# First quad's second expert pair in fp16 products, with its weights split in the second and third head

## The chip, the cores and the metric

The kernel runs on one core of a Trainium2 chip. The metric is the time of one execution on the device, in microseconds. TensorE (PE) multiplies matrices, its weight loads are shown apart (PEld); VectorE (DVE), ScalarE (ACT) and GpSimd (POOL) do the rest, and the sync engine (SP) issues the DMAs.

## The reference

Two layers, each a mixer and a mixture of experts, on 272 tokens (16 learned ones and 256 of the input) of 1024 channels.

```python
def hier_moe(h, w_group, b_group, w_router, b_router, w_gate, w_up, w_down):
    t = h.reshape(-1, D)
    gl = (t @ w_group).astype(f32) + b_group.astype(f32)
    gp = jax.nn.softmax(gl, axis=-1)
    g_val, g_idx = lax.top_k(gp, 1)                      # one of 4 groups
    ...
    top_v, top_i = lax.top_k(el_sel, TOP_K)              # two of its 4 experts
    w = jax.nn.softmax(top_v, axis=-1) * g_val
    ...
    hid = jax.nn.silu(jnp.einsum('nd,edf->nef', t, w_gate)) * jnp.einsum('nd,edf->nef', t, w_up)
    hid = hid * gate.astype(hid.dtype)[:, :, None]
    y = jnp.einsum('nef,efd->nd', hid, w_down)
```

The mixer of a layer is a chunked mLSTM of 4 heads beside a short gated convolution, both from one input projection, with one output projection behind them. A final RMS norm ends it. All inputs are fp32.

## The kernel before

**Dense part.** Per layer there are 64 tiles of 128 output columns: 4 heads of 14 (Q, K, two V, two GM, two CX, two CC, two CB, two GC) and 8 of the output projection. A tile's weights are 128x1024 fp32, loaded by SP into a ring of 7 slots `raw`. ScalarE writes the high fp16 half `w_hi` (`hi_dense`), VectorE the low half `w_lo` (`lo_dense`), and TensorE makes three fp16 products per block of k (high by high, high by low, low by high), 24 matmuls a tile (`three`). The engines run the same loop over head `h` and tile `i`: ScalarE in `head` is three tiles ahead with its high half, VectorE two. TensorE may start a tile when its low half is there and when the bank of the tile two before has been read: so the first V tile of a head (`i` = 2) waits for `qkv_ready`, the evacuation of that head's Q by VectorE. The end of a head on VectorE is a chain: at `i` = 13 the low part of the next head's second tile, two products L1600, `sig_c` L1605, the sigmoid on ScalarE, four combining ops, the next low part, Q's evacuation L1473. Below, "tile 14" and "tile 15" of a head are Q and K of the next one.

**MoE part.** The 16 experts are done in 4 quads of two pairs. The tokens of each expert are gathered into 64 slots by matmuls with one-hot rows `pick`; the gathered x of a quad is `xg` (8 blocks k, 4 experts of 64 slots). Pair `p`'s gate/up weights are 8 tiles in `m_raw`, its down weights 4. `gate_up(p, kp)` handles two blocks k of two experts in fp32: four matmuls, each two records of the trace. For pair 1 in quads 0 to 2 the last kp is done by `gate_up_parts` instead, in three fp16 products; for this ScalarE splits two weight tiles (`split_gu`, high half in `raw`) and the gathered x of the last two blocks, and VectorE makes the low parts (L1776, L1781). Down weights are split by `split_down` on both engines, high half L953, low half L1281. TensorE's order in a quad: gate/up of pair 0, of pair 1, turn the hidden rows, half of the next quad's gather, down 0, down 1, the other half of the gather, `turn_slots`, `combine`. In the first quad `turn_slots` stands between kp 1 and kp 2 of pair 0 and needs the gates from the routing (`gate_q`), which VectorE computes behind ScalarE's Exp L1111.

**Loads.** SP issues all loads in one order written out by hand, each behind the semaphore that frees its place. What is late in this order is late for all behind it.

## Time and profile before

| | us |
|---|---|
| median of 3 runs | 652.11 (651.55 to 652.24) |
| profiled execution, its own time | 651.97 |
| span of its trace | 650.2 |
| TensorE busy | 639.7 (98%) |
| VectorE busy | 486.5 (75%) |
| ScalarE busy | 360.2 (55%) |
| dense heads 2 to 4 of layer 0 | about 43 each |
| quads 2 and 3 of layer 0 | about 28 each |

The granted clock of TensorE is at its full 2.4 GHz level in nearly all stages (0.97 to 1.00 of it). A row of the timeline gives start and length of a group of like instructions in a row, and in square brackets the idle time ahead of it with what ended it. A matmul's row lasts longer than the distance to the next one, since matmuls are pipelined; the distance of starts is what it costs.

### The profile page before, as it was taken

Reading aid. Unit: us, or ns where it says so; the run is one execution under the profiler, and the core shown is the slowest. Engines: PE = TensorE matmul, PEld = TensorE weight load, DVE = VectorE, ACT = ScalarE, POOL = GpSimd, SP = SyncE. Lnnn points to the kernel's source line nnn. Section 1 sums busy time; section 2 is a strip of 40 time slices with the busy share of each in tenths; the row PEclk is TensorE's granted clock in tenths of the full one; section 3 lists DMA queues with packets and bytes.
Section 4 is the critical chain, followed back from the end, with each engine's and each line's share of the span. In section 5 each row is a group of like instructions: output and inputs, shape, how many; then the busy total and the mean of one; then the engine's idle time right before and its main releaser. Section 6 shows DMA issues by size and latency. Waiting matters only on the chain.

```text
span 650.2 us, 13076 instructions
## 1 busy us (share of the span) xinstructions
PE 639.7 (98%) x5194; PEld 471.4 (73%) x5194; DVE 486.5 (75%) x900; ACT 360.2 (55%) x632; POOL 90.1 (14%) x123
## 2 busy tenths in 40 slices
PE   9999999999999999999999999999999999999995
PEld 7788888888887745546368888888888884544633
DVE  7978677587584698796698775876858658879667
ACT  7765443643372576566395646444554448657634
POOL 4240120220203000000022402113011200000001
PEclk9999999999999999999999999999999999999999
DMA  8649839667451199999963498494864508999971
GB/s 325 218 162 342 309 125 403 213 221 267 130 173 55 30 395 410 408 409 409 394 235 106 154 355 325 167 414 166 320 228 151 178 0 328 409 409 408 409 302 67
DMA packets 48402, 171.15 MB, mean 263 GB/s; under 512 B 5457, under 2 KB 6737, under 8 KB 48337
## 3 DMA queue, kind: packets, MB, share of 16 engines
q1 hardware_dynamic: 48336, 170.26, 70.1%
q8 instruction: 43, 0.70, 0.4%
q14 instruction: 23, 0.18, 0.1%
HBM read 169.19 MB, written 1.05 MB: 262 GB/s over the span
## 4 chain that ended last, share of the span: by engine, by line
PE 93%; DVE 5%; ACT 1%; issue 0%; DVEq 0%; POOL 0%; ACTq 0%; POOLq 0%
PE acc L1848 18%; PE acc L1850 17%; PE acc L1849 17%; PE acc L2123 14%; PE num L1941 4%; PE acc L2100 3%; PE num L2100 2%; PE b_s L2028 2%; PE b_t L2028 2%; PE num L1848 1%; PE acc L1887 1%; PE num L1849 1%; PE num L1850 1%; PE b_s L2241 1%; PE acc L2136 1%; PE num L2232 1%
## 5 line engine op out<-in xcount | busy, mean ns | idle before, releaser
L1848 PE MATMUL acc<-x_parts,w_hi 128*128 128x272 f16 (+2 forms) x856 | 236.8, 277 | 0.3 <-ACT sig_m L932 0.3
L1850 PE MATMUL acc<-x_parts,w_lo 128*128 128x272 f16 (+2 forms) x856 | 236.6, 276 | 0.0
L1849 PE MATMUL acc<-x_parts,w_hi 128*128 128x272 f16 (+2 forms) x856 | 236.6, 276 | 0.0
L1213 DVE SCALAR_TENSOR_TENSOR w_lo<-raw,w_hi 128x1024 f16<-128x1024 f32 x124 | 151.9, 1229 | 28.3 <-ACT w_hi L865 28.0
L865 ACT ACTIVATE w_hi<-raw 128x1024 f16<-128x1024 f32 x124 | 126.5, 1049 | 38.8 <-DMA raw<-dense_w 38.7
L2123 PE MATMUL acc<-m_raw,x_parts 128*64 128x512 f32 x440 | 97.4, 595 | 0.0
L1848 PEld LDWEIGHTS acc<-x_parts,w_hi 128*128 128x128 f16 x856 | 83.7, 98 | 15.5 <-issue 1.3
L1850 PEld LDWEIGHTS acc<-x_parts,w_lo 128*128 128x128 f16 x856 | 83.7, 98 | 13.1
L1849 PEld LDWEIGHTS acc<-x_parts,w_hi 128*128 128x128 f16 x856 | 83.8, 98 | 13.0
L2123 PEld LDWEIGHTS acc<-m_raw,x_parts 128*64 128x64 f32 x440 | 30.7, 137 | 58.5 <-issue 58.3
L808 POOL TENSOR_TENSOR norm_buf<-norm_buf 128x272 f32<-128x272 f32 (+1 forms) x12 | 10.0, 831 | 246.4 <-ACT norm_buf L885 245.1
L820 POOL TENSOR_TENSOR sig_m<-sig_m,rstd 128x272 f32<-128x272 f32 (+1 forms) x16 | 17.4, 1086 | 173.7 <-ACT sig_m L932 173.7
L1281 DVE SCALAR_TENSOR_TENSOR raw<-raw,norm_buf 128x1024 f16<-128x1024 f32 x32 | 38.2, 1218 | 1.2 <-ACT norm_buf L953 1.1
L1281 DVE SCALAR_TENSOR_TENSOR w_lo<-m_raw,w_hi 128x1024 f16<-128x1024 f32 x32 | 37.0, 1217 | 0.0
L923 ACT ACTIVATE v_flat<-num,stat 128x256 f32<-128x256 f32 x20 | 8.2, 472 | 51.8 <-DVE stat L1593 51.8
L1848 PE MATMUL acc<-y_hi,w_hi 128*128 128x272 f16 (+1 forms) x128 | 35.3, 276 | 0.0
L1850 PE MATMUL acc<-y_hi,w_lo 128*128 128x272 f16 (+1 forms) x128 | 35.3, 276 | 0.0
L1849 PE MATMUL acc<-y_lo,w_hi 128*128 128x272 f16 (+1 forms) x128 | 35.3, 276 | 0.0
L1377 DVE TENSOR_TENSOR h_t<-num,h_t 128x256 f32<-128x256 f32 (+1 forms) x59 | 24.8, 431 | 10.6 <-PE num L1941 10.0
L953 ACT ACTIVATE norm_buf<-raw 128x1024 f16<-128x1024 f32 x32 | 31.9, 1057 | 1.0 <-DMA raw<-moe_w 1.0
L953 ACT ACTIVATE w_hi<-m_raw 128x1024 f16<-128x1024 f32 x32 | 31.3, 1068 | 0.8 <-issue 0.8
L1551 DVE SCALAR_TENSOR_TENSOR u<-acc,scratch 128x272 f32<-128x272 f32 (+1 forms) x16 | 6.9, 430 | 30.8 <-PE acc L1850 30.8
(343 smaller groups left out, 1040.1 us busy)
## 6 DMA issues: line engine op xcount, KB each, us to landing
m_raw<-moe_w SPq DMA_DIRECT2D x154, 512.0 KB, 11.7
raw<-dense_w SPq DMA_DIRECT2D x124, 512.0 KB, 5.0
raw<-moe_w SPq DMA_DIRECT2D x38, 512.0 KB, 13.6
m_raw<-dense_w SPq DMA_DIRECT2D x3, 512.0 KB, 15.0
h_t<-h_in SPq DMA_DIRECT2D x4, 272.0 KB, 4.0
out_t<-norm_buf SPq DMA_DIRECT2D x3, 256.0 KB, 2.7
raw<-dense_w SPq DMA_DIRECT2D x2, 256.0 KB, 5.3
prm_all<-params SPq DMA_DIRECT2D x2, 146.5 KB, 4.2
```

The lines of the kernel that those rows point to most:

```text
L865: act.activation(w_at(l, n)[0], raw_at(l, n), ACT.Copy, scale=W_SCALE).then_inc(hi_done, 1)
L953: act.activation(down_hi[p][:, i, :], down_slot(p, i), ACT.Copy, scale=W_SCALE)\
L1213: dve.scalar_tensor_tensor(lo, raw_at(l, n), W_SCALE, hi, ALU.mult, ALU.subtract).then_inc(lo_done, 1)
L1281: dve.scalar_tensor_tensor(down_lo[p][:, i, :], down_slot(p, i), W_SCALE, down_hi[p][:, i, :], ALU.mult, ALU.subtract).then_inc(down_split, 1)
L1377: return dve.tensor_tensor(h_t[:, m, cols], sum_bank(qd, m)[:, cols], h_t[:, m, cols], ALU.add)
L1848: pe.matmul(dst, hi, rhi, start=first, stop=False)
L1849: pe.matmul(dst, hi, rlo, start=False, stop=False)
L1850: return pe.matmul(dst, lo, rhi, start=False, stop=last)
L1941: mm = pe.matmul(sum_bank(qd, m)[:, cols], part[:, p, m * P:(m + 1) * P], back[:, p, cols], start=(p == 0 and part is ys_hi), stop=(p == 1 ...
L2028: mm = pe.matmul(bank[:, k % 2 * 4 * SLOTS:(k % 2 + 1) * 4 * SLOTS], part[:, t, k * P:(k + 1) * P], pick[:, t, :], start=(i == 0), stop=(i ...
L2100: mm = pe.matmul(y_ps(p, dh)[rows, :], hid_part[:, p, f, rows], w[:, f * 2 + e, dh * 512:(dh + 1) * 512], start=(f == 0 and part == 0), st ...
L2123: mm = pe.matmul(acc[p][e * SLOTS:(e + 1) * SLOTS, :], xg[:, k, at:at + SLOTS], tile(p, kp * 2 + e)[:, k % 2 * 512:(k % 2 + 1) * 512], sta ...
```

## The change

In both layers, for quad 0:

- All four kp of pair 1 are done by `gate_up_parts`, so all 8 weight tiles and all 8 blocks of x are split.
- The weight tiles are split in heads 1 and 2, four in each: ScalarE writes the high half to a place that later holds down weights (`first_tile_high`, at `i` = 0, 1, 2), VectorE writes the low half into the tile itself (`first_tile_low`, at `i` = 7), ScalarE moves the high half into the other half of the tile (`move_first_high`, two at `i` = 10 and two at 11).
- x is split in two sides: side 0 ahead of the Exp on ScalarE and ahead of the steps behind the Exp on VectorE; side 1 between the second and third down split of pair 0.
- `turn_slots` of quad 0 waits for the low parts of side 0.
- SP loads pair 1's gate/up tiles at head 0, pair 0's at head 1, and quad 0's first down tiles behind the last dense load. In quad 1 of layer 0 all eight gate/up tiles of pair 0 go ahead of the down tiles (in layer 1 they did already).
- In `combine` of a last quad the first product of pair m = 4 stands ahead of the wait for the last y (layer 0 only: in layer 1 the range is empty).

```diff
@@ SP
                     if h == 0:
+                        load_gu(l, 0, 1)
+                    if h == 1:
                         load_gu(l, 0, 0)
-                    if h == 1:
-                        load_gu(l, 0, 1)
-                    if h == 2:
-                        load_down(l, 0, 0)
                 load_dense(l, DENSE - 1)
+                sp.wait_ge(first_moved, (l + 1) * GU_TILES)
+                load_down(l, 0, 0)
                 load_down(l, 0, 1)
                 for q in range(1, QUADS):
-                    ahead = GU_TILES // 2 if l + 1 < DEPTH or q > 1 else GU_TILES
+                    ahead = GU_TILES // 2 if q > 1 else GU_TILES
@@ ScalarE
+FIRST_HEADS = (HEADS - 3, HEADS - 2)
+FIRST_HIGH = {0: [0], 1: [1], 2: [2, 3]}
+FIRST_LOW = CX0 + 1
+FIRST_MOVE = {CB0: [0, 1], CB0 + 1: [2, 3]}
...
                     if h or i > 2:
                         hi_dense(l, h * PER_HEAD + i + 3)
+                    if h in FIRST_HEADS:
+                        mine = FIRST_HEADS.index(h) * GU_TILES // 2
+                        for j in FIRST_HIGH.get(i, []):
+                            first_tile_high(l, mine + j)
+                        for j in FIRST_MOVE.get(i, []):
+                            move_first_high(l, mine + j)
...
+            def first_tile_high(l, i):
+
+                act.wait_ge(*gu_landing(l, 0, 1, i))
+                act.activation(first_high(i), gu_tile(l, 0, 1, i), ACT.Copy, scale=GU_SCALE).then_inc(gu_hi_ready, 1)
+
+            def move_first_high(l, i):
+
+                act.wait_ge(gu_split, l * SPLIT_STEPS + i + 1)
+                act.activation(first_parts(l, i)[0], first_high(i), ACT.Copy).then_inc(first_moved, 1)
...
-                take_gathered(l, l * QUADS, 0, early_ps)
+                take_first(l, 0)
+                take_first_parts(l, 0)
                 act.wait_ge(exp_in_ready, l + 1)
                 act.activation(small[:, 8:13, :], small[:, 0:5, :], ACT.Exp).then_inc(exp_ready, 1)
                 act.preload_act_table(ACT.Sigmoid)
-                take_gathered(l, l * QUADS, 1, [num[:, 0, :], num[:, 1, :]])
+                take_first(l, 1)
...
                             for i in range(DOWN):
                                 split_down(qd, 0, i)
-                            for e in range(2 if q + 1 < QUADS else 0):
+                                if q == 0 and i == 1:
+                                    take_first_parts(l, 1)
+                            for e in range(2 if 0 < q < QUADS - 1 else 0):
                                 split_gu(qd, e)
@@ VectorE
+            def first_tile_low(l, i):
+
+                dve.wait_ge(gu_hi_ready, l * HIGH_STEPS + i + 1)
+                dve.scalar_tensor_tensor(first_parts(l, i)[1], gu_tile(l, 0, 1, i), GU_SCALE, first_high(i), ALU.mult,
+                                         ALU.subtract).then_inc(gu_split, 1)
...
+                        if i == FIRST_LOW and h in FIRST_HEADS:
+                            for j in range(GU_TILES // 2):
+                                first_tile_low(l, FIRST_HEADS.index(h) * GU_TILES // 2 + j)
...
+                first_x_low(l, 0)
                 dve.wait_ge(exp_ready, l + 1)
...
                     for i in range(DOWN):
                         split_down(qd, 0, i)
-                    if q + 1 < QUADS:
-                        turn = l * (QUADS - 1) + q
+                        if q == 0 and i == 1:
+                            first_x_low(l, 1)
+                    if 0 < q < QUADS - 1:
@@ TensorE
+                early = range(half, ahead - 1)
+                for m in early:
+                    combine_pair(qd, m, 0)
                 pe.wait_ge(ys_lo_ready, (qd + 1) * 4)
...
-            def gate_up_parts(qd):
+            def gate_up_parts(qd, kp):
...
+                if q == 0:
+                    pe.wait_ge(first_moved, (l + 1) * GU_TILES)
+                pe.wait_ge(gu_split, l * SPLIT_STEPS + GU_TILES + KT + 4 * q)
...
-                                pe.wait_ge(xg_ready, l * QUADS * KP + KP // 2)
+                                pe.wait_ge(gu_split, l * SPLIT_STEPS + GU_TILES + KT // 2)
                                 turn_slots(l * QUADS)
...
-                            if p == 1 and kp == KP - 1 and q + 1 < QUADS:
-                                gate_up_parts(qd).then_inc(gu_done, 1)
+                            if p == 1 and (q == 0 or kp == KP - 1 and q + 1 < QUADS):
+                                gate_up_parts(qd, kp).then_inc(gu_done, 1)
```

The order of instructions below has the line numbers of each kernel: what is L865 before is L883 after (high half of a dense tile), L923 is L947 (scaling by the head's statistics), L940 is L964, L944 is L968 (sigmoids). L1028 is the move.

ScalarE at the end of head 1 of layer 0, tiles `i` = 9 to 13, before:

```order
L940 ACTIVATE sig_m<-sig_m 128x272 [waits gm_scaled] x2
L865 ACTIVATE w_hi<-raw 128x1024 [waits tiles_done,raw_landed5]
L923 ACTIVATE v_flat<-num,stat 128x256 [waits f_ready]
L923 ACTIVATE v_flat<-num,stat 128x256 x2
L865 ACTIVATE w_hi<-raw 128x1024 [waits tiles_done,raw_landed6]
L865 ACTIVATE w_hi<-raw 128x1024 [waits tiles_done,raw_landed0]
L944 ACTIVATE sig_c<-sig_c 128x272 [waits gc_read]
L865 ACTIVATE w_hi<-raw 128x1024 [waits tiles_done,raw_landed1]
```

The same place after:

```order
L964 ACTIVATE sig_m<-sig_m 128x272 [waits gm_scaled] x2
L883 ACTIVATE w_hi<-raw 128x1024 [waits tiles_done,raw_landed5]
L1028 ACTIVATE m_raw<-m_raw 128x1024 [waits gu_split] x2
L947 ACTIVATE v_flat<-num,stat 128x256 [waits f_ready]
L947 ACTIVATE v_flat<-num,stat 128x256 x2
L883 ACTIVATE w_hi<-raw 128x1024 [waits tiles_done,raw_landed6]
L1028 ACTIVATE m_raw<-m_raw 128x1024 [waits gu_split] x2
L883 ACTIVATE w_hi<-raw 128x1024 [waits tiles_done,raw_landed0]
L968 ACTIVATE sig_c<-sig_c 128x272 [waits gc_read]
L883 ACTIVATE w_hi<-raw 128x1024 [waits tiles_done,raw_landed1]
```

Two moves stand ahead of the scaling, two between the high halves of tiles 14 and 15.

VectorE in quad 0 of layer 0, from the slot gates to pair 0's gating, before:

```order
L1342 COPY v_flat<-misc 128x544
L1281 SCALAR_TENSOR_TENSOR w_lo<-m_raw,w_hi 128x1024 [waits down_hi_ready,slot_gate_ready]
L1281 SCALAR_TENSOR_TENSOR w_lo<-m_raw,w_hi 128x1024 [waits down_hi_ready] x3
L1776 SCALAR_TENSOR_TENSOR x_parts<-num,gain_parts,x_parts 128x128 [waits xg_ready]
L1776 SCALAR_TENSOR_TENSOR x_parts<-num,gain_parts,x_parts 128x128
L1781 SCALAR_TENSOR_TENSOR m_raw<-m_raw,raw 128x1024 [waits gu_hi_ready] x2
L1346 SCALAR_TENSOR_TENSOR sig_m<-acc,slot_gate,sig_m 128x256 [waits sg_ready]
```

The same place after (L1396 is the copy, L1335 the down split, L1415 the low x part, L1400 the gating):

```order
L1396 COPY v_flat<-misc 128x544
L1335 SCALAR_TENSOR_TENSOR w_lo<-m_raw,w_hi 128x1024 [waits down_hi_ready,slot_gate_ready]
L1335 SCALAR_TENSOR_TENSOR w_lo<-m_raw,w_hi 128x1024 [waits down_hi_ready]
L1415 SCALAR_TENSOR_TENSOR x_parts<-num,gain_parts,x_parts 128x128 [waits gu_hi_ready]
L1415 SCALAR_TENSOR_TENSOR x_parts<-num,gain_parts,x_parts 128x128 x3
L1335 SCALAR_TENSOR_TENSOR w_lo<-m_raw,w_hi 128x1024 [waits down_hi_ready] x2
L1400 SCALAR_TENSOR_TENSOR sig_m<-acc,slot_gate,sig_m 128x256 [waits sg_ready]
```

The low x parts went from behind four down splits to behind two, and from two to four; the two weight splits are gone from here.

TensorE in the same quad, from kp 3 of pair 0 to the hidden rows, before (L2123 fp32, L2136 fp16 products):

```order
L2123 MATMUL acc<-m_raw,x_parts 64x512 [waits gu_landed0_7,gu_landed0_6,xg_ready]
L2123 MATMUL acc<-m_raw,x_parts 64x512 x3
L2123 MATMUL acc<-m_raw,x_parts 64x512 [waits gu_landed1_1,gu_landed1_0]
L2123 MATMUL acc<-m_raw,x_parts 64x512 x3
L2123 MATMUL acc<-m_raw,x_parts 64x512 [waits gu_landed1_3,gu_landed1_2]
L2123 MATMUL acc<-m_raw,x_parts 64x512 x3
L2123 MATMUL acc<-m_raw,x_parts 64x512 [waits gu_landed1_5,gu_landed1_4]
L2123 MATMUL acc<-m_raw,x_parts 64x512 x3
L2136 MATMUL acc<-raw,x_parts 64x512 [waits gu_split]
```

And after (L2204 fp32, L2221 fp16 products):

```order
L2204 MATMUL acc<-m_raw,x_parts 64x512 [waits gu_landed0_7,gu_landed0_6,xg_ready]
L2204 MATMUL acc<-m_raw,x_parts 64x512 x3
L2221 MATMUL acc<-m_raw,x_parts 64x512 [waits gu_split,first_moved]
L2221 MATMUL acc<-m_raw,x_parts 64x512 x11
L2221 MATMUL acc<-m_raw,x_parts 64x512 [waits gu_split,first_moved]
L2221 MATMUL acc<-m_raw,x_parts 64x512 x11
```

Pair 1 waits for `gu_split` with its first step, not with its fourth.

## Rows read from the trace of the kernel before

**Rows 1.** Page, part 4: the chain that ended last, by engine

```profile
PE 93%; DVE 5%; ACT 1%; issue 0%; DVEq 0%; POOL 0%; ACTq 0%; POOLq 0%
```

**Rows 2.** The chain, quad 1 of layer 0: start us, us, what, records

```profile
251.90 12.17 PE acc L2123 x56
264.07 1.29 PE acc L2136 x12
```

**Rows 3.** Timeline, quad 0 of layer 0: start us, us, instructions [idle before]

```profile
226.87 8.80 PE L2123 MATMUL acc<-m_raw,x_parts 128*64 128x512 f32 x40
...
227.72 4.62 DVE L1281 SCALAR_TENSOR_TENSOR w_lo<-m_raw,w_hi 128x1024 f16<-128x1024 f32 x4
...
242.17 0.42 DVE L1355 TENSOR_TENSOR scratch<-num,scratch 128x256 f16<-128x256 f32 x1
```

**Rows 4.** Groups by line and form, 219 to 236 us: count, busy us, mean ns, idle

```profile
L976 ACT ACTIVATE x_parts<-num,gain_parts 128x128 f16<-128x128 f32 x2 | 0.6, 389 | 0.0
...
L1776 DVE SCALAR_TENSOR_TENSOR x_parts<-num,gain_parts,x_parts 128x128 f16<-128x128 f32 x2 | 0.6, 340 | 0.0
```

**Rows 5.** Timeline, gather, Exp and quad 0 of layer 1

```profile
532.95 0.84 ACT L972 ACTIVATE x_parts<-acc,prm_all 128x256 f32<-128x256 f32 x2 [2.74 <-PE acc L2307]
...
534.39 0.23 ACT L1111 ACTIVATE small<-small 128x15 f32<-128x15 f32 x1
...
536.47 0.18 DVE L1307 TENSOR_TENSOR gate_q<-gate_n,gate_q 128x12 f16<-128x12 f32 x1
...
538.55 0.26 PE L2067 MATMUL misc<-gate_q,scratch 128*128 128x6 f16 x4
...
538.98 8.80 PE L2123 MATMUL acc<-m_raw,x_parts 128*64 128x512 f32 x40
...
539.82 4.62 DVE L1281 SCALAR_TENSOR_TENSOR w_lo<-m_raw,w_hi 128x1024 f16<-128x1024 f32 x4
```

**Rows 6.** Timeline, VectorE at tiles 9 and 10 of head 1, layer 1

```profile
401.13 1.23 DVE L1213 SCALAR_TENSOR_TENSOR w_lo<-raw,w_hi 128x1024 f16<-128x1024 f32 x1 [0.91 <-ACT w_hi L865]
406.70 0.43 DVE L1551 SCALAR_TENSOR_TENSOR u<-acc,scratch 128x258 f32<-128x258 f32 x1 [4.35 <-PE acc L1850]
```

**Rows 7.** Timeline, ScalarE, VectorE and TensorE from head 1 to 2, layer 0

```profile
93.81 2.01 ACT L865 ACTIVATE w_hi<-raw 128x1024 f16<-128x1024 f32 x2
...
96.39 1.22 DVE L1213 SCALAR_TENSOR_TENSOR w_lo<-raw,w_hi 128x1024 f16<-128x1024 f32 x1
...
97.52 0.49 DVE L1600 SCALAR_TENSOR_TENSOR scratch<-b_s,prm_all,sig_m 128x272 f32<-128x272 f32 x1
...
97.93 0.49 DVE L1600 SCALAR_TENSOR_TENSOR scratch<-b_t,prm_all,sig_m 128x272 f32<-128x272 f32 x1
...
99.36 0.44 DVE L1605 SCALAR_TENSOR_TENSOR sig_c<-acc,rstd 128x272 f32<-128x272 f32 x1 [0.94 <-PE acc L1850]
...
100.18 3.88 ACT L865 ACTIVATE w_hi<-raw 128x1024 f16<-128x1024 f32 x4
...
104.08 0.43 DVE L1473 SCALAR_TENSOR_TENSOR norm_buf<-acc,rstd 128x272 f32<-128x272 f32 x1
...
104.72 0.28 PE L1848 MATMUL acc<-x_parts,w_hi 128*128 128x272 f16 x1
```

**Rows 8.** Timeline, the same place in layer 1

```profile
415.14 2.00 ACT L865 ACTIVATE w_hi<-raw 128x1024 f16<-128x1024 f32 x2
...
417.71 1.22 DVE L1213 SCALAR_TENSOR_TENSOR w_lo<-raw,w_hi 128x1024 f16<-128x1024 f32 x1
...
420.33 0.42 DVE L1605 SCALAR_TENSOR_TENSOR sig_c<-acc,rstd 128x256 f32<-128x256 f32 x1 [0.62 <-PE acc L1850]
...
424.89 0.42 DVE L1473 SCALAR_TENSOR_TENSOR norm_buf<-acc,rstd 128x256 f32<-128x256 f32 x1
...
425.53 0.28 PE L1848 MATMUL acc<-x_parts,w_hi 128*128 128x272 f16 x1
```

**Rows 9.** Timeline, TensorE in the combine of layer 0's last quad

```profile
329.85 0.29 PE L1941 MATMUL num<-v_flat,y_hi 128*128 128x272 f16 x1 [0.46 <-DVE y_lo L1372]
```

More of the change, by code:

```diff
@@ L461, in build @@
         gu_split = sem("gu_split")
+        first_moved = sem("first_moved")
         down_done = sem("down_done")
@@ L974, in take_gathered, with take_first, take_first_parts @@
                     if parts:
-                        for j in range(2):
-                            ins = act.activation(x_pair(0, j), pair_ps(qd, j), ACT.Copy, scale=gain_parts[:, l, j:j + 1])
+                        for k in (KT - 2, KT - 1):
+                            ins = act.activation(x_pair(0, k), pair_ps(qd, k), ACT.Copy, scale=gain_parts[:, l, k:k + 1])
                     ins.then_inc(xg_ready, 1)
+            def take_first(l, side):
+                for kp in (2 * side, 2 * side + 1):
+                    act.wait_ge(gathered, l * QUADS * KP + kp + 1)
+                    bank = [*early_ps, num[:, 0, :], num[:, 1, :]][kp]
+                    for j in range(2):
+                        k = 2 * kp + j
+                        ins = act.activation(xg[:, k, 0:2 * SLOTS], bank[:, j * 4 * SLOTS:j * 4 * SLOTS + 2 * SLOTS],
+                                             ACT.Copy, scale=prm(l, C_FFN + k, C_FFN + k + 1))
+                    ins.then_inc(xg_ready, 1)
+            def take_first_parts(l, side):
+                for k in range(side * KT // 2, (side + 1) * KT // 2):
+                    ins = act.activation(x_pair(0, k), pair_ps(l * QUADS, k), ACT.Copy, scale=gain_parts[:, l, k:k + 1])
+                ins.then_inc(gu_hi_ready, 1)
+            def first_tile_high(l, i):
[4 more added lines that the diff above has]
+                act.activation(first_parts(l, i)[0], first_high(i), ACT.Copy).then_inc(first_moved, 1)
             def split_gu(qd, e):
@@ L2001, in combine @@
                         pe.wait_ge(h_added, qd * KT + m - ahead + 1)
-                    combine_pair(qd, m, 0)
+                    if m not in early:
+                        combine_pair(qd, m, 0)
                     combine_pair(qd, m, 1).then_inc(combined, 1)
@@ L2126, in gate_up @@
                 return mm
-            def gate_up_parts(qd):
+            def gate_up_parts(qd, kp):
                 l, q = divmod(qd, QUADS)
-                pe.wait_ge(gu_split, (l * (QUADS - 1) + q + 1) * 4)
+                if q == 0:
+                    pe.wait_ge(first_moved, (l + 1) * GU_TILES)
+                pe.wait_ge(gu_split, l * SPLIT_STEPS + GU_TILES + KT + 4 * q)
+                parts = [first_parts(l, kp * 2 + e) if q == 0 else gu_parts(l, q, e) for e in range(2)]
                 products = [(0, 0), (1, 0), (0, 1)]
                 for j in range(2):
-                    for x, w in products:
+                    k = 2 * kp + j
+                    for i, (x, w) in enumerate(products):
                         for e in range(2):
                             mm = pe.matmul(acc[1][e * SLOTS:(e + 1) * SLOTS, :],
-                                           x_pair(x, j)[:, e * SLOTS:(e + 1) * SLOTS],
-                                           gu_parts(l, q, e)[w][:, j * 512:(j + 1) * 512],
-                                           start=False, stop=(j == 1 and w == 1))
+                                           x_pair(x, k)[:, e * SLOTS:(e + 1) * SLOTS],
+                                           parts[e][w][:, j * 512:(j + 1) * 512],
+                                           start=(k == 0 and i == 0), stop=(k == KT - 1 and i == 2))
                 return mm
```

38 lines of the change are left out of this document (27 added, 11 removed).

## The prediction

> **What bounds the kernel now.** The chain of work that ended last is read first: TensorE has 93% of it and VectorE 5% [rows 1]. TensorE is busy without a gap in nearly every stage, so the time moves by what TensorE no longer has to do, and by any new moment in which it waits. Two kinds of places count: the first quad of each MoE stage, where work is taken off TensorE, and the dense heads, where ScalarE and VectorE get the work that this needs. There the timeline tells how long before TensorE wants something the other engine has it ready; the margin is what a longer chain may use up.
>
> **1. What TensorE saves.** The second quad of layer 0 does seven fp32 steps (a step is one kp: two k blocks, two experts) in 12.17 us, 56 records, so 1.74 us a step, and the one step in fp16 products in 1.29 us [rows 2]. In the first quad of either layer three more steps of the second pair go from 1.74 to 1.29: 3 x 0.45 = 1.35 us, 2.7 us in both layers, if their inputs are there.
>
> **2. They are not all there.** The second pair's steps start, in before, two fp32 steps after the slot matmuls: 226.87 + 3.48 = 230.35 in layer 0 [rows 3]. After the change every one of them waits for all x parts, and the low parts of k 4 to 7 are made on VectorE behind two of the four down splits. The first split starts at 227.72 and four take 4.62 us; a split of 1024 columns lasts 1.22, so the spacing is (4.62 - 1.22) / 3 = 1.135, and two end their turn at 229.99. A low x part of 128 columns lasts 340 ns, and two take 0.60, so the spacing is 0.26 [rows 4]: four are done at 229.99 + 0.78 + 0.34 = 231.11, and TensorE goes on at about 231.16, a wait of 0.81. Four fp16 steps later it is at 236.32. Before it was at 226.87 + 5 x 1.74 + 1.29 = 236.86. So 0.5 of the 1.35 us is left. Layer 1 is the same with its own times: the splits start at 539.82, the parts are ready at 543.26, TensorE ends at 548.42 in place of 538.98 + 8.70 + 1.29 = 548.97 [rows 5]: 0.55 less. What is late next: sigmoid, silu, gate product and the subtraction L1355 of pair 1 follow from the end of these steps, and TensorE's second down projection waits for that subtraction (in layer 0 it ends at 242.59) [rows 3]. That chain moves up by the same 0.5, and TensorE's own work between (gather, first down) moves up by more, since the slot placing that it waited for loses the 2 weight splits ahead of it. So the gain that comes through is 0.5 us a layer, **1.0 us** in all. The two weight splits that leave this place on each engine, and the two down splits that now stand ahead of the x parts, cost nothing further: VectorE gets through its four down splits and four low parts at about 233.4, and ScalarE is free before the first sigmoid.
>
> **3. The routing chain.** Ahead of the Exp ScalarE now has four gathered activations of 128 columns and four high parts where it had four of 256, and VectorE has four low parts ahead of the steps that lead to the slot matmul. An activation of 128 columns lasts 389 ns, two take 0.6, so the spacing is about 0.25 [rows 4]. Layer 1: from 532.95 eight of them, with the second bank ready in time, end at 535.09 instead of an Exp at 534.39; four low parts later VectorE goes on 1.5 us later than before, the gate parts that ended at 536.65 end at 538.17, and the slot matmul starts at 538.55 [rows 5]. 0.4 us of cover is left; in layer 0 a little more. I charge nothing. It costs from the moment at which these ops run longer than their spacing here.
>
> **4. The splits in the heads.** Per layer ScalarE gets 8 weight splits and 8 moves of the high half, VectorE 8 low parts, spread over heads 1 and 2. On VectorE four low parts (4.5 us at the spacing 1.135) stand behind tile 9's low part. In layer 1 VectorE there waits 0.91 us and, after a 1.23 us op, 4.35 us for TensorE [rows 6]: 5.3 us, so the burst fits with 0.7 to spare, and in layer 0 with more. On ScalarE the four high parts fall in its long wait for the next dense load, the first two moves in the one for VectorE's head statistics. The other **two moves are the ones that reach TensorE**. They stand between the high parts of tiles 14 and 15. Two activations of 128x1024 f16 out of f32 back to back are 0.945 us apart (3.88 for four) [rows 7]; no row has one that reads f16, so I take this form for the moves. The high part of tile 15 then ends at 93.81 + 3 x 0.945 + 1.05 = 97.70, not 95.82. VectorE wanted it at 96.39 and gets it at 97.74. Behind it are the low part (1.13) and two products of 0.41 spacing, so that its sig_c product for tile 13 starts at 99.70 instead of 99.36 (there it waited for TensorE): 0.34 late. From there on no gap absorbs it: sigmoid, three combining ops, a low part, and the evacuation of tile Q, which ended at 104.51, end 0.34 later. TensorE's first matmul of the next V tile, which waits for that evacuation, stood at 104.72. With 0.05 from end to release it starts at 104.90: **0.18 us**. In layer 1 the tiles are shorter, and less is covered: the high part of tile 15 ends at 415.14 + 2.84 + 1.05 = 419.03, VectorE was ready at 417.71, the product starts at 421.0 instead of 420.33, and the evacuation that ended at 425.31 ends at 425.98, against a first matmul at 425.53 [rows 8]: **0.50 us**. The third head repeats the pattern with the same spacings. Sum: 2 x 0.18 + 2 x 0.50 = **1.36 us** of new waits. The bounds: nothing, if a move of f16 takes half (then 14's and 15's parts are 1.9 us apart and 0.34 vanishes in layer 0 and 0.67 is all but covered in layer 1), and 2.7 us (0.67 at each of the four places) if the margins at TensorE are not there. The nearer row is the f32 form, so I take 1.36.
>
> The Trainium skill, page "ScalarE: Activation LUTs", section "What ACT_TABLE_LOAD costs", says that an ACTIVATE costs the same per element in fp32 and bf16. It speaks against the cheap move; by it the sum stays at 1.36, and no row here has a 16-bit source on ScalarE.
>
> **5. Loads.** The same bytes are moved. The first pair's and second pair's first quad swap places, both long ahead of use. The down tiles of quad 0 now follow the last dense load, some 180 us into layer 0, 40 us ahead of their first use. The gate/up loads of quad 1 go in front of down loads that wait for the down splits: TensorE does not wait for a load in either order. Zero, and up to 0.5 us either way as a bound.
>
> **6. The early combine** (one pair of layer 0's last quad). TensorE waits there 0.46 us for VectorE's y_lo [rows 9], so two matmuls fit; but what follows is VectorE's alternation of additions and low parts, which they don't shorten. Zero.
>
> **Sum.** -1.0 + 1.36 = +0.36 us. The profiled execution took 651.97 us, 0.14 under the median of 652.11; 651.97 + 0.36 = 652.33, and on the median 652.47. I forecast **652.4 us**, no difference that can be told: a comparison of this kernel tells about 0.2%, 1.3 us.
>
> **Rivals.**
> A, the moves do not reach TensorE (a move is quicker, or the V tile is not held by Q's evacuation). For it: no row shows the move. Against: the margin in the rows is 0.2 us. Time: 652.11 - 1.0 = 651.1.
> B, the full saving. The second pair's x parts are in time and the heads give nothing back: 652.11 - 2.7 = 649.4. Against it stands the order on VectorE, which puts two splits ahead of four low parts. It would need low parts of nearly no time.
> C, slower by the routing chain. Place: the eight ScalarE and four VectorE ops between the gather and the slot matmul. If each ran at its full duration, 0.39 and 0.34 [rows 4], layer 1's gate parts would end at 538.17 + 8 x 0.14 + 4 x 0.08 = 539.6, 1.1 us behind the 538.55 of the matmul that waits for them; layer 0 about 0.4 behind; and the side-1 low parts 0.3 later in each layer. That adds 1.1 + 0.4 + 0.6 = 2.1: 654.5. It decides from 0.4 us of extra length in layer 1, and is told from no change from about 0.9 us.
> D, the change does not do what it says on the path: TensorE's steps stay as long as in fp32, since 12 fp16 matmuls with 12 weight loads of 64 columns replace 8 records. Against it: the 1.29 us step in the same kernel [rows 2]. Time 652.11 + 1.36 + 0.8 = 654.3.
>
> **How the numbers follow.** Forecast case 0.52 (651.6 to 653.3 by the bounds of the moves and the loads), A 0.20, B 0.07, C 0.13, D 0.02, and 0.06 for something in the heads that these rows don't show, slower. The range leaves out B and the far half of C and D: 650.7 to 654.1. Faster by over 0.2% (under 650.8): B and the lower edge of A, 0.15. Slower (over 653.4): C, D, the unseen and the upper edge of the forecast, 0.25. Within: 0.60.
>
> **What would show it.** Right: in the first quad the fp16 group has 96 matmuls more and takes 5.2 us for four steps, TensorE waits about 0.8 us before it for VectorE's x parts; ScalarE's moves last 1.05 us; in heads 2 and 3 TensorE waits 0.2 us (layer 0) and 0.5 us (layer 1) for the evacuation of Q. Wrong: the moves far under 1 us, no wait at the V tile, a wait ahead of the slot matmul, or VectorE late at the CC tile behind the burst. The forecast falls if any one of the waits comes out 1 us off.

## The result and the profile after

| | before | after |
|---|---|---|
| median, first comparison | 651.99 us (651.44 to 652.24, 7 runs) | 653.92 us (652.87 to 654.85, 7 runs) |
| ratio after to before, first comparison | | 1.003 (1.002 to 1.004) |
| the same on two other chips | | 1.0016 (1.0007 to 1.0025), 1.0015 (1.0006 to 1.0023) |
| profiled execution, own time | 651.97 | 652.87 |
| its span | 650.2 | 651.1 |
| TensorE busy | 639.7 | 637.7 |
| VectorE busy | 486.5 | 506.9 |
| ScalarE busy | 360.2 | 388.7 |

The change makes the kernel 0.15 to 0.3% slower: 1.9 us on the medians of the first comparison, 1.5 and 0.9 on the others (653.77 against 652.3, 653.07 against 652.14). The profiled execution is 0.9 us above before's; the stages and rows below are read from it. TensorE was relieved of 2.0 us of busy time, but its share of the chain fell from the 93% of [rows 1]. Parts 1 and 4 of the page:

```profile
PE 637.7 (98%) x5218; PEld 471.4 (72%) x5218; DVE 506.9 (78%) x924; ACT 388.7 (60%) x672; POOL 91.4 (14%) x123
...
PE 87%; DVE 7%; ACT 3%; issue 1%; DMA 1%; SPq 0%; DVEq 0%; ACTq 0%
```

To see where the time went, I cut both spans at the same two VectorE instructions: the start of `y_lo` at the end of a head (L1691 after) and of the copy that follows the slot gates of a quad (L1396 after). The table has the lengths of the stages between these cuts, in us. The columns "moves", "xparts" and "both_spread" are experiments told below. The last stage is reckoned from the span as it is rounded there, and is good to 0.05:

| stage | before | after | moves | xparts | both_spread |
|---|---|---|---|---|---|
| start to end of head 1 | 58.92 | 58.83 | 58.91 | 58.66 | 58.90 |
| heads 2 to 4, layer 0 | 130.13 | 130.48 | 130.13 | 130.48 | 130.14 |
| projection, routing | 38.32 | 38.57 | 39.70 | 38.57 | 38.57 |
| quad 0 | 25.30 | 24.97 | 24.97 | 24.04 | 24.04 |
| quads 1 and 2 | 57.24 | 57.24 | 57.24 | 57.24 | 57.23 |
| quad 3, head 1 of layer 1 | 72.25 | 72.26 | 72.24 | 72.60 | 72.62 |
| heads 2 to 4, layer 1 | 122.95 | 124.00 | 123.04 | 123.99 | 122.95 |
| projection, routing | 34.37 | 34.38 | 34.36 | 34.37 | 34.37 |
| quad 0 | 24.48 | 24.13 | 24.13 | 23.22 | 23.21 |
| quads 1 and 2 | 54.54 | 54.55 | 54.54 | 54.56 | 54.55 |
| quad 3 to the end | 31.70 | 31.69 | 31.74 | 32.17 | 32.52 |
| span | 650.2 | 651.1 | 651.0 | 649.9 | 649.1 |

(The 39.70 of "moves" is a stretch of lower clock in that execution, told at the end; it adds 1.1 us there and has nothing to do with the edit.)

After minus before: -0.09 + 0.35 + 0.25 - 0.33 + 0.01 + 1.05 + 0.01 - 0.35 + 0.01 - 0.01 = +0.90. So quad 0 gains 0.33 and 0.35, the heads lose 0.35 and 1.05, and the routing of layer 0 loses 0.25.

The timeline of the changed kernel in the routing, in quad 0 of both layers and around the V tiles of layer 1 (start us, length us, instructions, in brackets the idle time ahead), answering to [rows 3], [rows 5], [rows 6] and [rows 8]:

```profile
214.68 0.24 DVE L1750 SCALAR_TENSOR_TENSOR lg<-misc,rstd_tok,prm_all 128x20 f32<-128x20 f32 x1 [2.20 <-ACT rstd_tok L1155]
215.08 0.38 DVE L1750 SCALAR_TENSOR_TENSOR lg<-misc,rstd_tok,prm_all 128x20 f32<-128x20 f32 x2 [0.16 <-issue]
...
217.13 0.18 PE L2380 MATMUL misc<-sel,before 128*128 128x16 f16 x1 [0.35 <-DVE sel L1771]
...
226.32 0.18 DVE L1361 TENSOR_TENSOR gate_q<-gate_n,gate_q 128x12 f16<-128x12 f32 x1
226.79 0.31 PE L2148 MATMUL misc<-gate_q,scratch 128*128 128x6 f16 x6
227.38 3.65 PE L2204 MATMUL acc<-m_raw,x_parts 128*64 128x512 f32 x16
228.24 2.35 DVE L1335 SCALAR_TENSOR_TENSOR w_lo<-m_raw,w_hi 128x1024 f16<-128x1024 f32 x2
230.50 1.12 DVE L1415 SCALAR_TENSOR_TENSOR x_parts<-num,gain_parts,x_parts 128x128 f16<-128x128 f32 x4
231.77 5.37 PE L2221 MATMUL acc<-m_raw,x_parts 128*64 128x512 f16 x48 [0.74 <-DVE x_parts L1415]
237.07 0.44 PE L2168 MATMUL num<-ident,sig_c 128*128 128x128 f32 x2
...
399.83 5.70 DVE L1427 SCALAR_TENSOR_TENSOR m_raw<-m_raw 128x1024 f16<-128x1024 f32 x4
405.45 1.21 DVE L1267 SCALAR_TENSOR_TENSOR w_lo<-raw,w_hi 128x1024 f16<-128x1024 f32 x1
406.89 0.43 DVE L1626 SCALAR_TENSOR_TENSOR u<-acc,scratch 128x258 f32<-128x258 f32 x1 [0.23 <-PE acc L1927]
...
416.28 2.00 ACT L1028 ACTIVATE m_raw<-m_raw 128x1024 f16<-128x1024 f16 x2
418.17 1.05 ACT L883 ACTIVATE w_hi<-raw 128x1024 f16<-128x1024 f32 x1
419.26 1.23 DVE L1267 SCALAR_TENSOR_TENSOR w_lo<-raw,w_hi 128x1024 f16<-128x1024 f32 x1 [1.28 <-ACT w_hi L883]
421.19 0.41 DVE L1680 SCALAR_TENSOR_TENSOR sig_c<-acc,rstd 128x256 f32<-128x256 f32 x1
425.74 0.42 DVE L1545 SCALAR_TENSOR_TENSOR norm_buf<-acc,rstd 128x256 f32<-128x256 f32 x1
426.22 0.29 PE L1925 MATMUL acc<-x_parts,w_hi 128*128 128x272 f16 x1 [0.34 <-DVE norm_buf L1545]
467.73 0.29 PE L1925 MATMUL acc<-x_parts,w_hi 128*128 128x272 f16 x1 [0.34 <-DVE norm_buf L1545]
...
539.27 0.18 DVE L1361 TENSOR_TENSOR gate_q<-gate_n,gate_q 128x12 f16<-128x12 f32 x1
539.81 0.25 PE L2148 MATMUL misc<-gate_q,scratch 128*128 128x6 f16 x4
540.23 3.65 PE L2204 MATMUL acc<-m_raw,x_parts 128*64 128x512 f32 x16
544.61 5.37 PE L2221 MATMUL acc<-m_raw,x_parts 128*64 128x512 f16 x48 [0.72 <-DVE x_parts L1415]
549.91 0.44 PE L2168 MATMUL num<-ident,sig_c 128*128 128x128 f32 x2
```

What to see there. In quad 0 TensorE's two fp32 steps take 3.48 of distance (the 3.65 is a length), so that it would be free at 230.86, and it starts the fp16 group at 231.77: it stands for 0.91 us, of which the row shows 0.74 as idle since the length of a last matmul is counted as busy. The low parts end at 231.62. At the end of the head the chain is as forecast, instruction by instruction: two moves, then the high part of tile 15 at 418.17, the low part behind it, for which VectorE has waited 1.28, the `sig_c` product, Q's evacuation at 425.74, and TensorE waits. In the routing the gate parts end at 226.50 and 539.45 and the slot matmuls stand at 226.79 and 539.81: 0.29 and 0.36 of cover is left.

### The profile page after: what moved, and what is told of

It reads as the page before. It is cut to its first block, busy times and chain, and to the rows that moved or that the text cites. A ratio compares the mean times of both kernels' runs of the same rounds, so it can differ in the third digit from the quotient of the medians.

```text
span 651.1 us, 13187 instructions
## 1 busy us (share of the span) xinstructions
PE 637.7 (98%) x5218; PEld 471.4 (72%) x5218; DVE 506.9 (78%) x924; ACT 388.7 (60%) x672; POOL 91.4 (14%) x123
## 3 DMA queue, kind: packets, MB, share of 16 engines
HBM read 169.19 MB, written 1.05 MB: 261 GB/s over the span
## 4 chain that ended last, share of the span: by engine, by line
PE 87%; DVE 7%; ACT 3%; issue 1%; DMA 1%; SPq 0%; DVEq 0%; ACTq 0%
PE acc L1925 16%; PE acc L1926 16%; PE acc L1927 16%; PE acc L2204 13%; PE num L2018 4%; PE acc L2181 3%; PE acc L2221 2%; PE num L2181 2%; PE b_s L2109 2%; PE b_t L2109 2%; PE num L1925 1%; DVE raw L1335 1%; PE num L1926 1%; PE num L1927 1%; PE b_s L2326 1%
## 5 line engine op out<-in xcount | busy, mean ns | idle before, releaser
L883 ACT ACTIVATE w_hi<-raw 128x1024 f16<-128x1024 f32 x124 | 128.0, 1051 | 13.8 <-DMA raw<-dense_w 13.6
L2204 PE MATMUL acc<-m_raw,x_parts 128*64 128x512 f32 x392 | 87.0, 595 | 0.0
L2204 PEld LDWEIGHTS acc<-m_raw,x_parts 128*64 128x64 f32 x392 | 27.2, 137 | 51.7 <-issue 51.5
L838 POOL TENSOR_TENSOR sig_m<-sig_m,rstd 128x272 f32<-128x272 f32 (+1 forms) x16 | 14.8, 922 | 176.6 <-ACT sig_m L956 176.6
L1335 DVE SCALAR_TENSOR_TENSOR raw<-raw,norm_buf 128x1024 f16<-128x1024 f32 x32 | 38.2, 1219 | 1.2 <-ACT norm_buf L977 1.1
L1335 DVE SCALAR_TENSOR_TENSOR w_lo<-m_raw,w_hi 128x1024 f16<-128x1024 f32 x32 | 37.1, 1218 | 0.0
L947 ACT ACTIVATE v_flat<-num,stat 128x256 f32<-128x256 f32 x20 | 8.2, 472 | 44.2 <-DVE stat L1668 44.2
L2018 PE MATMUL num<-v_flat,y_hi 128*128 128x256 f16 (+1 forms) x118 | 27.2, 276 | 0.5 <-DVE y_lo L1444 0.5
```

Of the source, the lines that this page charges most:

```text
L883: act.activation(w_at(l, n)[0], raw_at(l, n), ACT.Copy, scale=W_SCALE).then_inc(hi_done, 1)
L1335: dve.scalar_tensor_tensor(down_lo[p][:, i, :], down_slot(p, i), W_SCALE, down_hi[p][:, i, :], ALU.mult, ALU.subtract).then_inc(down_split, 1)
L2018: mm = pe.matmul(sum_bank(qd, m)[:, cols], part[:, p, m * P:(m + 1) * P], back[:, p, cols], start=(p == 0 and part is ys_hi), stop=(p == 1 ...
L2204: mm = pe.matmul(acc[p][e * SLOTS:(e + 1) * SLOTS, :], xg[:, k, at:at + SLOTS], tile(p, kp * 2 + e)[:, k % 2 * 512:(k % 2 + 1) * 512], sta ...
```

## The experiments

Each edit is to the changed kernel unless it says otherwise. The kernels of one group ran on one chip with the kernel before between them.

**First group: the two suspected waits, one at a time and together.** The moves:

```diff
-FIRST_MOVE = {CB0: [0, 1], CB0 + 1: [2, 3]}
+FIRST_MOVE = {CB0: [0, 1, 2, 3]}
```

> The changed kernel with all four moves of a head at i = 10, none between the high parts of tiles 14 and 15. Theory 1 (the two moves at i = 11 hold up VectorE's chain to Q's evacuation, and TensorE waits for it: 0.18 us at each of two V tiles in layer 0 and 0.50 and 0.53 in layer 1): all four waits vanish, since ScalarE had 5.1 us of waiting left at i = 10 behind two moves and gets only 1.9 us more. The time falls by 1.4 us against the changed kernel. Theory 2 (what makes the head longer is VectorE's burst of four low parts, 5.7 us where I had 4.6): the waits stay and the time is unchanged. Either way I expect nothing in the MoE part to change.

Measured: 651.85 us (651.11 to 653.07), the changed kernel 653.77 beside it, ratio to before 0.9993 (0.9983 to 1.0002). In the table its heads take 130.13 and 123.04 us, 0.35 and 0.96 less than after and those of before within 0.1. ScalarE's rows in head 2 of layer 1:

```profile
408.37 3.90 ACT L1028 ACTIVATE m_raw<-m_raw 128x1024 f16<-128x1024 f16 x4
...
415.51 0.84 ACT L947 ACTIVATE v_flat<-num,stat 128x256 f32<-128x256 f32 x2 [3.24 <-DVE stat L1668]
```

Behind four moves ScalarE still waits 3.24 us. Theory 1 holds: the moves between tiles 14 and 15 cost 1.31 us, and VectorE's burst (the four low parts in a row) at most 0.09 in this profile. The medians differ by 1.9 us, more than the stages explain.

The x parts:

```diff
@@ ScalarE
                 take_first(l, 1)
+                take_first_parts(l, 1)
...
                                 split_down(qd, 0, i)
-                                if q == 0 and i == 1:
-                                    take_first_parts(l, 1)
@@ VectorE
+                    if q == 0:
+                        first_x_low(l, 1)
                     for i in range(DOWN):
                         split_down(qd, 0, i)
-                        if q == 0 and i == 1:
-                            first_x_low(l, 1)
```

> The changed kernel with the x parts of k 4 to 7 ahead of the first down split on both engines, not behind the second. Theory 1: the waits of 0.74 and 0.72 us ahead of the fp16 group vanish, the second down projection is not held by the later splits, and the time falls by 1.4 to 1.5 us. Rival: the splits, now 1.3 us later on both engines, hold the first down projection or the sigmoid of pair 0, and what was gained comes back as a wait further on; then the time is within 0.4 us of the changed kernel's.

Measured: 652.05 us (651.55 to 653.59), 1.7 under the changed kernel on this chip, ratio to before 0.9995 (0.9985 to 1.0005). Quad 0 takes 24.04 and 23.22 us, 0.93 and 0.91 less than after, which is the whole 0.91 read above and not only the 0.74 of the row. But 0.34 and 0.48 come back at the end of each layer, so that 1.02 of the 1.84 us stays in this profile. The rival was half right: something comes back further on, but it is not the down splits of quad 0 that hold it. Rows of the last quads of this kernel:

```profile
324.38 1.06 ACT L883 ACTIVATE m_raw<-m_raw 128x1024 f16<-128x1024 f32 x1 [0.24 <-DMA m_raw<-dense_w]
325.35 1.06 ACT L1211 ACTIVATE y_hi<-num 128x512 f16<-128x512 f32 x2
329.27 0.29 PE L2017 MATMUL num<-v_flat,y_hi 128*128 128x272 f16 x1 [0.79 <-DVE y_lo L1443]
...
628.05 1.06 ACT L977 ACTIVATE norm_buf<-raw 128x1024 f16<-128x1024 f32 x1 [0.77 <-DMA raw<-moe_w]
629.33 1.06 ACT L977 ACTIVATE norm_buf<-raw 128x1024 f16<-128x1024 f32 x1 [0.23 <-DMA raw<-moe_w]
```

In layer 0 ScalarE waits 0.24 us for a dense tile of the next layer and then makes `y_hi`, out of which VectorE makes `y_lo`; TensorE's wait for `y_lo` is 0.79, where it was 0.46 in [rows 9] and in the changed kernel. In the changed kernel ScalarE does not wait for that tile. In layer 1 ScalarE waits 0.77 us for a tile of the last down weights that the changed kernel doesn't wait for (there only the second of the two waits stands, 0.23 too). ScalarE comes to this place 1.68 us earlier than in the changed kernel, and the second tile lands only 0.83 us earlier. TensorE then waits 0.23 for `sig_c` and 0.26 for `scratch`, where it waited 0.16 for `scratch` alone: 0.33 of the 0.48. The rest is an idle time of TensorE ahead of the last products, 0.26 here, with nothing that it waited for. From 240 to 300 us the loads move 409 GB/s without a break in this kernel and in the changed one, so that they have little room to come earlier when TensorE is ahead.

Both edits together:

> Both edits together. They touch different stages, so the gains add: 2.9 us under the changed kernel, about 651.0 on the median and 1 us under the kernel before. If the changed kernel's median has a further loss that its profile did not show (the median stands 1.9 us above before's, the two profiled executions only 0.9 apart), that part stays.

Measured: 651.61 us (650.33 to 652.61), ratio to before 0.9981 (0.9971 to 0.9991): 2.2 under the changed kernel, where 2.9 was expected. Its profile shows the missing part in the last quads: TensorE's wait for `y_lo` is 0.80 again, at the end it waits 0.29 for `sig_c` and 0.26 for `scratch`, and the idle time with nothing waited for is 0.59.

The changed kernel once more:

> The changed kernel once more, for a second profile. The first profile was of its fastest execution, 1 us under its median. Theory 1: the extra lies in one stage of the heads, where VectorE's burst of low parts runs into its next tile in some executions; then a wait of TensorE for VectorE shows behind tile 9 of heads 2 and 3. Theory 2: it lies in many small differences of the granted clock; then the same rows have the same waits and the stages are longer in proportion. The median should come out at 653.9 within 0.5.

Measured: 653.77 us (652.85 to 654.74). Its profiled execution has a span of 652.9, 1.8 above the first one, and all head stages, quads and waits are the same to 0.02 us. The 1.8 lies in three places: 0.35 at the start, 1.1 in the routing of layer 0, where the granted clock falls (theory 2 names the clock, but it is one place and no proportion), and some 0.4 at the end, where TensorE shows 0.55 us idle with nothing that it waited for. This idle time belongs to the execution and not to an edit: the same kernel has none of it in its first profile. Theory 1 does not hold for this execution.

**Second group: the parts that I had set at zero, and the routing's cover.** The kernel with both edits again:

> The kernel with both edits once more (all moves at i = 10, the second side's x parts ahead of the down splits), for a second interval and a profile of another execution. Theory 1 (the gains of the two edits add, and part of them is given back in the last quad of each layer, where TensorE then waits for down weights that land no earlier): median 651.6, ratio to before 0.998 to 0.999, waits of 0.3 us for sig_c and 0.26 for scratch in layer 1's last quad. Theory 2 (nothing is given back; the tail stall of the first profile was this execution's own): those waits are there but the last stage is 0.5 us shorter than in the first profile.

Measured: 650.75 us (649.83 to 652.37), ratio 0.9979 (0.997 to 0.9988). The waits forecast by theory 1 are there (0.31 for `sig_c`, 0.26 for `scratch`, 0.80 for `y_lo`); the idle time without a cause is 0.45, and the last stage is 0.2 shorter than in the first profile and not 0.5, so theory 2 is out. In this execution something else shows, a wait of TensorE at tile 10 of head 2 in layer 1:

```profile
392.63 1.06 ACT L883 ACTIVATE w_hi<-raw 128x1024 f16<-128x1024 f32 x1 [4.39 <-DMA raw<-dense_w]
...
400.30 5.70 DVE L1426 SCALAR_TENSOR_TENSOR m_raw<-m_raw 128x1024 f16<-128x1024 f32 x4
...
414.80 0.27 PE L1924 MATMUL acc<-x_parts,w_hi 128*128 128x256 f16 x1 [0.72 <-DVE w_lo L1266]
```

The dense tile landed 10.9 us behind the cut at the end of head 1; in the other profiles of changed kernels this is 8.9 to 10.2. The kernel before has 10.3 there and loses nothing by it. Here VectorE comes late to its four low parts and has no room left behind them, and the heads of layer 1 take 1.0 us more than in the kernel before.

The routing, lengthened (to the kernel with both edits; `spare` is a new buffer):

```diff
+                dve.wait_ge(gu_hi_ready, l * HIGH_STEPS + GU_TILES + 1)
+                for k in range(KT // 2):
+                    dve.scalar_tensor_tensor(spare[:, k, :], pair_ps(l * QUADS, k), gain_parts[:, l, k:k + 1],
+                                             x_pair(0, k), ALU.mult, ALU.subtract)
                 first_x_low(l, 0)
                 dve.wait_ge(exp_ready, l + 1)
```

> The kernel with both edits, and on VectorE the four low parts of side 0 made twice (the first time to a spare place), ahead of the steps that lead to the slot matmul. Theory (the chain from Exp to the gates has 0.31 us of cover in layer 0 and 0.36 in layer 1, and costs in full beyond it): four more low parts are 1.06 us, so TensorE waits 0.75 and 0.70 us ahead of the slot matmul, and the time rises by 1.4 us against the kernel with both edits. Rival (VectorE has more slack there than its rows show, or what is lost is taken back in later quads whose weights TensorE waits for): under 0.5 us.

Measured: 651.98 us (651.2 to 653.77), 1.2 above the kernel with both edits. The slot matmul of each layer now waits:

```profile
227.49 0.29 PE L2152 MATMUL misc<-gate_q,scratch 128*128 128x6 f16 x6 [0.81 <-DVE gate_q L1361]
330.01 0.29 PE L2022 MATMUL num<-v_flat,y_hi 128*128 128x272 f16 x1 [0.68 <-DVE y_lo L1444]
539.51 0.24 PE L2152 MATMUL misc<-gate_q,scratch 128*128 128x6 f16 x4 [0.70 <-issue]
```

The third of these rows names nothing that was waited for, but the gate parts end 0.10 us ahead of it. The stages of routing are 0.85 and 0.75 us longer, 1.6 in all. At the ends of the layers 0.3 and 0.8 us less is spent than in the kernel with both edits (72.48 against 72.77, 31.70 against 32.5), 0.45 of the 0.8 being the idle time without a cause, which this profile has not. So the cover was 0.2 to 0.3 us, and the routing costs in full beyond it, less some 0.3 us a layer that the loads forgive. This shows the giving back from the other side.

The order of the loads alone, put into the kernel before:

```diff
                     if h == 0:
+                        load_gu(l, 0, 1)
+                    if h == 1:
                         load_gu(l, 0, 0)
-                    if h == 1:
-                        load_gu(l, 0, 1)
-                    if h == 2:
-                        load_down(l, 0, 0)
                 load_dense(l, DENSE - 1)
+                load_down(l, 0, 0)
```

(and the number of tiles ahead in quad 1 as in the change).

> The kernel before with the changed order of loads alone. Theory: zero within 0.2%, since TensorE waits for no load. Rival: part of the 0.6 us by which the changed kernel's median stands further above before's than its first profile did comes from here, through loads that are behind in the last quad; then the median rises by 0.3 to 0.7 us and a wait for moe_w shows on ScalarE.

Measured: 652.26 us against 652.07, ratio 1.0002 (0.9993 to 1.0011). No new wait. Zero, as expected.

The early combine alone, put into the kernel before:

```diff
+                early = range(half, ahead - 1)
+                for m in early:
+                    combine_pair(qd, m, 0)
                 pe.wait_ge(ys_lo_ready, (qd + 1) * 4)
...
-                    combine_pair(qd, m, 0)
+                    if m not in early:
+                        combine_pair(qd, m, 0)
```

> The kernel before with the early combine matmuls alone. Theory: zero; the 0.46 us wait of TensorE for y_lo moves behind the two matmuls and gets shorter by about 0.25, and layer 1 starts when VectorE's additions let it, no earlier. Rival: 0.2 us faster in layer 0, a quarter of what the comparison can tell.

Measured: 652.33 us against 652.07, ratio 1.0004 (0.9995 to 1.0013). Zero, but not by the reason that I gave: TensorE's wait stands at the same matmul and is 0.45 us. It is the wait for the third `y_lo` of four. The matmuls that the change moves stand eight further on, ahead of the wait for the fourth, where nothing is waited for.

**Third group: the burst.** One of a head's four low parts made at `i` = 4:

```diff
-                        if i == FIRST_LOW and h in FIRST_HEADS:
-                            for j in range(GU_TILES // 2):
+                        if h in FIRST_HEADS:
+                            for j in {GM0: [0], FIRST_LOW: [1, 2, 3]}.get(i, []):
```

> The changed kernel again, on the same chip as the two below, and a third profile. Its first profile was 0.9 us above before's, its medians 1.5 to 1.9. Theory (late landing and burst): in some executions a dense tile's weights land over 10.2 us behind the start of y_lo at the end of head 1 of layer 1, VectorE is late at its four low parts, which leave it 0.24 us, and TensorE waits up to 0.7 us at tile 10 of head 2. An execution near 653.5 shows such a wait, one near 652.9 doesn't. Rival: all executions have the same waits in the heads, and the difference lies in the start and in the last stage.

> The changed kernel with one of the four low parts of a head made at i = 4, where VectorE waits 0.4 to 2.3 us for ScalarE's next high part, and three at i = 7. Theory (late landing and burst): the three leave VectorE 1.4 us more room, late landings are covered, the median falls by 0.3 to 0.6 us against the changed kernel on this chip, and the slowest executions come down most. Rival: nothing changes within 0.2 us, since the burst never reached TensorE but in one execution of eleven.

> The same spreading in the kernel with both edits (four moves at i = 10, second side's x parts ahead of the down splits). Expected 2.5 to 3.0 us under the changed kernel on this chip, 1.2 to 1.6 us under the kernel before, ratio 0.998, with less spread over its executions than the 2.5 us of the kernel with both edits.

Measured: the changed kernel 653.07 us (652.64 to 654.73), with the spreading 653.19 (652.77 to 654.51), with both edits and the spreading **650.44 us** (649.65 to 651.79), ratio to before **0.997** (0.9961 to 0.998). Spreading alone did nothing here (the rival holds). On this chip the changed kernel's median is only 0.9 above before's, as its profile says (651.0 of span, the same waits as the first to 0.02 us). So the late landing with its wait has been seen in one profile of the ten of changed kernels, the one profiled execution of the changed kernel above 653.5 (654.74) does not show it, and that it raised the medians of the first two comparisons is not shown. With both edits the spreading goes with the best time measured, 1.7 us under before and 2.6 under the changed kernel; how much of it is the spreading's was not measured on one chip. In its stages nothing to speak of is left of the 1.40 us of the heads, quad 0 gains 1.26 and 1.27, the ends of the layers take 0.37 and 0.82 back (0.45 of the 0.82 idle with nothing waited for), the routing of layer 0 its 0.25.

## Why the prediction was right or wrong

The forecast was 652.4 us and no difference that can be told. The range held the time; the direction did not come out, since the first comparison has it slower by 0.2 to 0.4%. By the profiled executions +0.36 was forecast and +0.90 came. The median of 653.92 lies 0.2 under the upper end of the range, and its distance from before is twice what the profile accounts for: that the range held it owes something to luck.

1 and 2, quad 0. Forecast: 0.5 us a layer comes through. Came: 0.33 and 0.35. The mechanism was right (the low parts end at 231.62, 0.51 behind the forecast, which is just what the whole trace was late by then), but two terms were mis-sized: a fp16 step costs 1.32 to 1.33 us (5.30 over four) and not the 1.29 of the chain's row, and from the end of the low parts to TensorE's start it is 0.15 and not 0.05. That is 0.24 less than the 0.54 worked out for layer 0; before's own six steps took 10.03 and not 9.99, which gives 0.04 back. This **term of -1.0 is the largest miss in the sum**: it measured -0.68. The sign "96 matmuls more" was a slip of counting: the four fp16 steps have 48, which is 36 more than before in each first quad.

3, the routing chain. Right where I looked: the spacings held, layer 1's slot matmul kept 0.36 us of the 0.4, and the kernel with four more low parts shows that it costs beyond that. In layer 0, of which the prediction shows no row, the cover is 0.29 and not a little more than 0.4. Not forecast were 0.25 us in the routing of layer 0. VectorE stands for 0.16 us between the first two of the three logit scalings (L1750), with nothing that it waited for: their starts are 0.40 apart, where they are 0.15 in the kernel before. Its chain is later by this 0.25, and TensorE, which wants the selected rows at 217.13, waits 0.35 for them where it did not wait before. The pause is in all ten profiles with the changed instruction stream and in none of the three with the stream of before. That it comes from where the stream is fetched in pieces is a guess; it wasn't tried.

4, the heads. Forecast 0.18 twice and 0.50 twice, 1.36. Came 0.35 + 1.05 = 1.40, and the kernel without the two moves gives 1.31 of it back. A move lasts 1.06 us with a 16-bit source, where a high part lasts 1.04: rival A is out. The Trainium skill, page "ScalarE: Activation LUTs", section "What ACT_TABLE_LOAD costs", has an ACTIVATE cost the same per element in fp32 and bf16. The trace agrees, for an fp16 source (1.06 against 1.04). The burst of low parts was mis-sized: 5.70 us instead of 4.5, so that 0.23 of the forecast 0.7 spare was left.

5, the loads: zero, shown alone. But that TensorE "does not wait for a load in either order" hid the other thing that loads do here, which decided the edits later: what is saved in quad 0 meets them in the last quad.

6, the early combine: zero, shown alone, by a wrong reading of which `y_lo` [rows 9] waits for.

The rivals B, C and D did not come; what the routing of layer 0 lost came by the pause told under 3, and not by the longer operations that C named.

Sum: 0.32 of the 0.54 us between forecast and profile is the quad's term, 0.25 the routing's, 0.04 the heads', -0.09 the start. What stays open is the rest of the median: in the first comparison it is 1.9 us above before's and in the second 1.5, where the changed kernel's profiles have 0.9 to 1.0 outside of start, clock and tail. The fallen clock told below does not explain it: taking only the executions whose mean granted clock is above 0.995, the medians are 653.5 against 652.0 in the second comparison and 652.9 against 652.1 in the third. Three other places were seen in which executions differ, the start (58.66 to 59.18), the idle time ahead of the last products (0 to 0.59) and once the late landing (0.8 to 1.0); their shares in the medians were not measured.

## What to carry to other kernels

Work put into another engine's waiting time has to be placed by the chain that runs there, not by the sum of its gaps: the same eight moves cost 1.3 us between the high parts of two tiles that are wanted and next to nothing one tile earlier, where ScalarE has 5 us of waiting. When a saving is made early in a stage whose loads run at full rate, read the waits for loads at the end of that stage before counting it: here 0.3 us a layer of 0.9 was given back. And a wait in a row belongs to the matmul that it stands at: find in the program which step of the semaphore it is for before moving work in front of it.

## What had not been expected of the hardware

**VectorE and GpSimd hold each other up.** The four low parts have both sources in SBUF, as [rows 6]'s low part has. With two GpSimd operations that start in their course they take 5.69 us: the two low parts that start while a GpSimd operation runs last 1.75 each, the other two 1.21. In another head one GpSimd operation had been started before them; they take 4.61 us, and it is the GpSimd operation that stands. Rows of the kernel with both edits:

```profile
400.35 5.69 DVE L1426 SCALAR_TENSOR_TENSOR m_raw<-m_raw 128x1024 f16<-128x1024 f32 x4
400.95 1.21 POOL L845 TENSOR_TENSOR scratch<-scratch,rstd 128x258 f32<-128x258 f32 x1 [1.60 <-ACT scratch L956]
403.59 1.38 POOL L845 TENSOR_TENSOR scratch<-scratch,rstd 128x258 f32<-128x258 f32 x1 [1.43 <-ACT scratch L956]
...
439.29 8.52 POOL L838 TENSOR_TENSOR sig_m<-sig_m,rstd 128x256 f32<-128x256 f32 x1 [1.76 <-ACT sig_m L956]
441.47 4.61 DVE L1426 SCALAR_TENSOR_TENSOR m_raw<-m_raw 128x1024 f16<-128x1024 f32 x4
448.61 0.43 DVE L1625 SCALAR_TENSOR_TENSOR u<-acc,scratch 128x258 f32<-128x258 f32 x1 [1.39 <-POOL scratch L845]
```

The GpSimd operation of L838 that lasts 8.52 beside VectorE's unbroken stream (two low parts of dense tiles, then the four) takes 1.04 at 398.31 and 0.7 to 1.6 at its other places (spans on GpSimd are rough, the order of size is not), and VectorE then waits 1.39 us for GpSimd's next one. The Trainium skill, page "SBUF — State Buffer", section "SBUF: two separate sides", calls the port pair that the two engines share an exclusive lock, held for a whole instruction, while the other engine blocks, and names VectorE operations with two SBUF inputs, against a GpSimd operation that reads SBUF, among those that take it. The rows agree with it so far as either is longer beside the other: a low part 1.75 against 1.21, an operation of L845 1.21 and 1.38 against the 0.74 that most of its like take. That the one stands for the whole length of the other they do not show.

**The granted clock falls for between 3 and 4 us in the routing of layer 0, in some executions, and not by the change.** Four of the thirteen profiles show it, one of them the kernel before with the new order of loads alone. Of the 95 executions of the kernel before on the three chips of the experiments, 24 have a mean granted clock of 0.994, and their median is 1.4 us above that of the others (653.4 against 652.0). TensorE has small matmuls with short waits between them there; why the clock falls in one execution and not in the next is not shown. From the second profile of the changed kernel, windows of TensorE: us, busy us (instructions), granted clock, DMA share, GB/s:

```profile
210.00:215.00 5.00, 5.00 (x44) 0.97 0.00 0
215.00:217.00 2.00, 2.00 (x12) 0.50 0.02 4
217.00:219.00 2.00, 2.00 (x21) 0.72 0.00 0
219.00:221.00 2.00, 1.92 (x16) 1.00 0.00 0
```

0.50 is the 1.2 GHz level. The first profile has 1.00 in all four windows, and the stage from the last head to the first slot gates is 1.1 us shorter in it (38.57 against 39.7). With the stream of before the stage is 38.32 at full clock and 39.7 with the fallen one as well: there the pause of VectorE told under 3 no longer costs anything.
